# Last expert units in another order, and the final norm on two engines

**Trace summary.** One profiled execution on the slowest core, in us unless ns is written; L12 is line 12 of the kernel. 1 busy time (PEld: TensorE's weight loads), 2 busy tenths in 40 slices (PEclk: granted clock), 3 DMA queues, 4 the chain that ended last, 5 costly groups with the idle time before them and its releaser, 6 DMA issues.

```text
span 1300.8 us, 16319 instructions
## 1 busy us (share of the span) xinstructions
PE 1256.2 (97%) x6685; PEld 893.7 (69%) x6685; DVE 753.2 (58%) x726; ACT 599.6 (46%) x648; POOL 87.1 (7%) x94
## 2 busy tenths in 40 slices
PE   8999999998999799999999999999999999999996
PEld 6987999997987555666655666655566666566552
DVE  5996445445994754555555555555555555554443
ACT  5465433444463444555543444444445554344442
POOL 2510000000431200000000000000000000000000
PEclk8999999999999899999999999999999999999999
DMA  9523555553400799999999999999999999899991
GB/s 371 198 94 121 188 181 190 187 178 137 149 2 1 310 426 428 427 428 428 427 428 383 424 425 426 428 427 403 400 420 427 427 428 428 372 428 428 427 427 74
DMA packets 36165, 419.44 MB, mean 322 GB/s; under 512 B 5786, under 2 KB 6016, under 8 KB 6912
## 3 DMA queue, kind: packets, MB, share of 16 engines
q1 hardware_dynamic: 36096, 418.49, 78.5%
HBM read 417.43 MB, written 1.05 MB: 322 GB/s over the span
## 4 chain that ended last, share of the span: by engine, by line
PE 79%; DMA 9%; DVE 8%; ACT 2%; issue 1%; SPq 0%; POOL 0%; DVEq 0%; ACTq 0%
PE bank L1609 19%; PE bank L1629 12%; PE bank L1335 12%; PE bank L1615 10%; PE bank L1634 6%; DMA raw<-in_experts 5%; PE bank L1537 5%; PE bank L1321 4%; PE bank L1416 3%; DVE w_lo L1190 3%; DMA raw_more<-in_experts 3%; PE bank L1592 1%; ACT w_hi L725 1%; PE bank L1669 1%; PE bank L1663 1%
## 5 line engine op out<-in xcount | busy, mean ns | idle before, releaser
L1190 DVE TENSOR_TENSOR w_lo<-raw,w_hi 128x2048 fp32r<-128x2048 f32 x106 | 240.6, 2290 | 116.8 <-ACT w_hi L725 116.4
L725 ACT ACTIVATE w_hi<-raw 128x2048 fp32r<-128x2048 f32 x106 | 200.9, 1913 | 103.2 <-DMA raw<-in_experts 62.9
L1609 PE MATMUL bank<-w_hi,t_hi 128*128 128x512 f32 x448 | 180.8, 404 | 7.4 <-DVE w_lo L1190 7.4
L1190 DVE TENSOR_TENSOR w_lo<-raw_more,w_hi 128x2048 fp32r<-128x2048 f32 x62 | 141.0, 2291 | 72.8 <-ACT w_hi L725 72.4
L315 DVE TENSOR_TENSOR w_lo<-raw,w_hi 128x2048 fp32r<-128x2048 f32 x59 | 138.0, 2341 | 77.6 <-ACT w_hi L311 77.6
L1609 PE MATMUL bank<-w_hi,t_lo 128*128 128x512 f32 x448 | 177.3, 396 | 0.0
L1609 PE MATMUL bank<-w_lo,t_hi 128*128 128x512 f32 x448 | 177.2, 396 | 0.0
L725 ACT ACTIVATE w_hi<-raw_more 128x2048 fp32r<-128x2048 f32 x62 | 117.4, 1912 | 61.7 <-DMA raw_more<-in_experts 39.2
L311 ACT ACTIVATE w_hi<-raw 128x2048 fp32r<-128x2048 f32 x59 | 112.9, 1913 | 53.0 <-PE bank L1537 31.3
L1335 PE MATMUL bank<-t_hi,w_hi 128*128 128x256 f32 x416 | 119.3, 287 | 5.1 <-DVE t_lo L887 5.1
L1629 PE MATMUL bank<-raw,t_half 128*64 128x512 f32 x528 | 120.6, 595 | 0.0
(11 more groups left out here) (258 smaller groups left out, 1913.9 us busy)
## 6 DMA issues: line engine op xcount, KB each, us to landing
raw<-in_experts SPq DMA_DIRECT2D x102, 2048.0 KB, 14.5
raw_more<-in_experts SPq DMA_DIRECT2D x66, 2048.0 KB, 14.5
raw<-in_w_in SPq DMA_DIRECT2D x18, 1024.0 KB, 5.1
raw<-in_ffn_w_gate SPq DMA_DIRECT2D x11, 1024.0 KB, 4.9
raw<-in_ffn_w_up SPq DMA_DIRECT2D x11, 1024.0 KB, 4.8
raw<-in_ffn_w_down SPq DMA_DIRECT2D x11, 1024.0 KB, 4.9
raw<-in_w_out SPq DMA_DIRECT2D x8, 1024.0 KB, 4.9
const<-in_constants SPq DMA_DIRECT2D x1, 1308.0 KB, 11.8
```

The lines of the kernel that those rows point to most:

```text
L725: act.activation(w_hi[:, c % SPLIT, :], raw_slot(m), ACT.Copy).then_inc(hi_done, 1)
L1190: dve.tensor_tensor(w_lo[:, c % SPLIT, :], raw_slot(AT[FULL, s, block]), w_hi[:, c % SPLIT, :].bitcast(F32), ALU.subtract).then_inc(lo_don ...
L1609: ins = pe.matmul(bank[i][:, :], t, w[b][:, k, i, :], start=(block == 0 and k == 0 and (a, b) == (0, 0)), stop=(block == 3 and k == 1 and ...
```

**Starting point.**

| what | before |
|---|---|
| median of 3 runs | 1305.36 us (1305.12 to 1307.63) |
| profiled execution, its time | 1302.54 us |
| profiled execution, its span | 1300.8 us |
| PE, DVE, ACT busy | 97%, 58%, 46% |
| mean granted clock of TensorE | 0.991 |
| last gate and up unit of the full expert ends | about 1261.5 us |
| last gate and up unit of the half expert ends | about 1272.3 us |
| DMA, last two of 40 slices (32.5 us each) | 427 and 74 GB/s |
| last sum into x ends | 1292.9 us |
| last quarter of the norm ends | 1298.2 us |

**Reference program.**

```python
def moe(h, w_router, w_gate, w_up, w_down):
    ...
    y = jnp.zeros_like(t)
    for e in range(N_EXPERTS):
        y = y + gates[:, e:e + 1].astype(t.dtype) * swiglu(t, w_gate[e], w_up[e], w_down[e])
    return y.reshape(B, S, D)

def rmsnorm(x, g):
    xf = x.astype(jnp.float32)
    y = xf * lax.rsqrt(jnp.mean(xf * xf, axis=-1, keepdims=True) + EPS)
    return (y * g.astype(jnp.float32)).astype(x.dtype)
...
    return rmsnorm(x, final_norm_g)
```

**Patch.** The order of the last four units is full down, half gate and up, half down, in the loads, on ScalarE, VectorE and TensorE. Each quarter's full scatter is followed by its half scatter. x times the gain is formed on VectorE as each of three quarters comes, and ScalarE scales these by the inverse root; VectorE norms the fourth. The stores of these stand ahead of the branch, and inside the branch they are made again. The result goes to `final`, a view of two slots of the ring.

```diff
@@ -74,7 +74,8 @@
 def expert_plan():
 
     plan = [(role, *u) for s in range(STEPS) for role in (FULL, HALF) for u in step_units(s)]
-    return plan + [(role, *u) for role in (HALF, FULL) for u in step_units(STEPS)]
+    down = {role: [(role, *u) for u in step_units(STEPS)] for role in (FULL, HALF)}
+    return plan[:-2] + down[FULL] + plan[-2:] + down[HALF]
 
 
 PLAN = expert_plan()
@@ -217,6 +218,8 @@
             a, w = CONST[name]
             return const[:, a:a + w]
 
+        final = raw_more[:, 0, :].rearrange("p (t n) -> p t n", t=NT)
+
         ident, before, ones, mean = (const_ap(n) for n in ("ident", "before", "ones", "mean"))
 
 
@@ -232,7 +235,7 @@
         sq_summed, ms_done, rms_done = sem("sq_summed"), sem("ms_done"), sem("rms_done")
         h_normed = sem("h_normed")
         h_turned, t_hi_done, t_lo_done = sem("h_turned"), sem("t_hi_done"), sem("t_lo_done")
-        stored = sem("stored")
+        stored, gain_applied, act_normed = sem("stored"), sem("gain_applied"), sem("act_normed")
         PER_LAYER = dict(
             chan_loaded=16 * 5, chan_turned=1, chan_done=1, sinks_loaded=16, pw_loaded=16 * 4, pw_zeroed=1, gate_done=1,
             glu_done=1, z_copied=WIN_UNITS - 2, conv_done=NEAR_TAPS * NC_CH + 1, conv_mean=1, conv_centred=1, conv_squared=1,
@@ -432,6 +435,15 @@
                 sp.dma_start(raw_pair(m), two(experts_v, expert[r] * (ITEM // 2) + at_block)).then_inc(expert_loaded(m)[0], 16)
                 if m == RING:
                     sp.dma_start(gain_last[:, :], t_in["final_norm_g"].unsqueeze(0).broadcast_to([P, DM])).then_inc(last_gain_loaded, 16)
+            def quarter(v, q):
+                return v[:, q // 2, (q % 2) * 512:(q % 2 + 1) * 512]
+
+            for q in range(4):
+                if q < 3:
+                    sp.wait_ge(act_normed, q + 1)
+                else:
+                    sp.wait_ge(h_normed, 9)
+                sp.dma_start(quarter(out_v, q), quarter(final, q)).then_inc(stored, 16)
             sp.wait_ge(table_made, 1)
             sp.wait_ge(half_used, PAIRS * ITEM)
             sp.wait_ge(lo_done, OVER_BASE)
@@ -444,10 +456,11 @@
                         source = one(experts_v[:, :, n % 2, :], e[n % 2] * (ITEM // 2) + n // 2)
                         sp.wait_ge(lo_done, j * ITEM + (OVER_BASE + k - RAW + 1))
                         sp.dma_start(raw[:, k % RAW, :], source).then_inc(raw_loaded[k % RAW], 16)
-            for q in range(4):
-                sp.wait_ge(h_normed, 8 + q + 1)
-                half = slice((q % 2) * 512, (q % 2 + 1) * 512)
-                sp.dma_start(out_v[:, q // 2, half], h[:, q // 2, half]).then_inc(stored, 16)
+                sp.wait_ge(stored, 16 * 4)
+                for q in range(4):
+                    sp.wait_ge(h_normed, 9 + q + 1)
+                    sp.dma_start(quarter(out_v, q), quarter(final, q)).then_inc(stored, 16)
+                sp.wait_ge(stored, 16 * 8)
             sp.wait_ge(stored, 16 * 4)
 
 
@@ -543,6 +556,7 @@
                         pool.tensor_scalar(pick[:, t, 128:192], slots[:, 0:64], rank[:, t, b:b + 1], None,
                                            ALU.is_equal).then_inc(picks_made, 1)
 
+            inverse_rms(4)
             pool.wait_ge(table_made, 1)
             n_over = pool.value_load(table[0:1, 0:1], min_val=0, max_val=3)
             with pool.If(n_over > 0):
@@ -562,7 +576,7 @@
                     for t in range(NT):
                         pool.tensor_scalar(pick_g[:, t, 0:128], slots, mine[:, t:t + 1], mine[:, 2 + t:3 + t],
                                            ALU.is_equal, ALU.mult).then_inc(gate_picks_made, 1)
-            inverse_rms(4)
+                inverse_rms(5)
 
 
         @block.scalar
@@ -783,26 +797,38 @@
                     round_x(n + 1, i - 3, 3)
                 if s:
                     copy_half(s - 1)
-                if s + 1 < STEPS:
-                    for u in step_units(s + 1)[:2]:
-                        expert_hi(*u)
+                if s + 1 == STEPS:
+                    round_full(s)
+                for u in step_units(s + 1)[:2]:
+                    expert_hi(*u)
                 act_half_gate(s)
                 if s and i == 0:
                     copy_y_half(s - 1)
-            round_full(STEPS - 1)
             copy_half(STEPS - 1)
-            for u in step_units(STEPS):
-                expert_hi(*u)
+            copy_full(STEPS - 1)
             copy_y_half(STEPS - 1)
-            copy_full(STEPS - 1)
+
+            def square_quarter(q, first_sum, first_update):
+                act.wait_ge(sq_summed, first_sum + q)
+                act.wait_ge(x_updated, first_update + q + 1)
+                sum_squares(q // 2, q % 2, (q % 2) * 512, 512, gact[:, :])
 
             def last_squares(first_sum, first_update):
                 for q in range(4):
-                    act.wait_ge(sq_summed, first_sum + q)
-                    act.wait_ge(x_updated, first_update + q + 1)
-                    sum_squares(q // 2, q % 2, (q % 2) * 512, 512, gact[:, :])
-
-            last_squares(SUMMED[3], 12 + 4 * (PAIRS - 1))
+                    square_quarter(q, first_sum, first_update)
+
+            def scale_quarter(q):
+                act.wait_ge(gain_applied, q + 1)
+                act.wait_ge(rms_done, 8 + q // 2 + 1)
+                v = final[:, q // 2, (q % 2) * 512:(q % 2 + 1) * 512]
+                act.activation(v, v, ACT.Copy, scale=small[:, 2 + q // 2:3 + q // 2]).then_inc(act_normed, 1)
+
+            for q in range(3):
+                square_quarter(q, SUMMED[3], 12 + 4 * (PAIRS - 1))
+            scale_quarter(0)
+            square_quarter(3, SUMMED[3], 12 + 4 * (PAIRS - 1))
+            scale_quarter(1)
+            scale_quarter(2)
             act.wait_ge(table_made, 1)
             n_over = act.value_load(table[0:1, 0:1], min_val=0, max_val=3)
             with act.If(n_over > 0):
@@ -845,24 +871,24 @@
 
             def mean_square(n, t):
 
-                dve.wait_ge(sq_summed, (SUMMED[n - 1] if n else 0) + PARTS[n] * (t + 1))
+                if n < 5:
+                    dve.wait_ge(sq_summed, (SUMMED[n - 1] if n else 0) + PARTS[n] * (t + 1))
                 total = squares[:, t, 0:1]
-                if PARTS[n] > 1:
+                if n:
                     total = small[:, t:t + 1]
-                    link(dve.tensor_reduce(total, squares[:, t, 0:PARTS[n]], AX, ALU.add))
+                    link(dve.tensor_reduce(total, squares[:, t, 0:2], AX, ALU.add))
                 dve.tensor_scalar(small[:, 2 + t:3 + t], total, 1.0 / DM, EPS, ALU.mult, ALU.add).then_inc(ms_done, 1)
 
             def norm_rows(n, t):
 
                 dve.wait_ge(rms_done, 2 * n + t + 1)
-                if n < 4:
-                    dve.tensor_scalar(h[:, t, :], x[:, t, :], small[:, 2 + t:3 + t], None, ALU.mult).then_inc(h_normed, 1)
-                else:
-                    dve.wait_ge(last_gain_loaded, 16)
-                    for i in range(2):
-                        half = slice(i * 512, (i + 1) * 512)
-                        dve.scalar_tensor_tensor(out=h[:, t, half], in0=x[:, t, half], scalar=small[:, 2 + t:3 + t],
-                                                 in1=gain_last[:, half], op0=ALU.mult, op1=ALU.mult).then_inc(h_normed, 1)
+                dve.tensor_scalar(h[:, t, :], x[:, t, :], small[:, 2 + t:3 + t], None, ALU.mult).then_inc(h_normed, 1)
+
+            def last_norm(n, q):
+                t, half = q // 2, slice((q % 2) * 512, (q % 2 + 1) * 512)
+                dve.wait_ge(rms_done, 2 * n + t + 1)
+                dve.scalar_tensor_tensor(out=final[:, t, half], in0=x[:, t, half], scalar=small[:, 2 + t:3 + t],
+                                         in1=gain_last[:, half], op0=ALU.mult, op1=ALU.mult).then_inc(h_normed, 1)
 
             def update_and_norm(n, sums, made, made_before, last_made, updates):
 
@@ -1236,18 +1262,28 @@
                     add_scattered(n - 1, 3, 3)
                 if i > 2 and n + 1 < PAIRS:
                     rest_x(n + 1, i - 3, 3)
-                if s + 1 < STEPS:
-                    for u in step_units(s + 1)[:2]:
-                        expert_lo(*u)
+                if s + 1 == STEPS:
+                    rest_full(s)
+                for u in step_units(s + 1)[:2]:
+                    expert_lo(*u)
                 hid_of_half(s)
-            rest_full(STEPS - 1)
-            for u in step_units(STEPS):
-                expert_lo(*u)
             copy_full(STEPS - 1)
+
+            def apply_gain(q):
+                t, half = q // 2, slice((q % 2) * 512, (q % 2 + 1) * 512)
+                dve.wait_ge(x_updated, 12 + 4 * (PAIRS - 1) + q + 1)
+                dve.tensor_tensor(final[:, t, half], x[:, t, half], gain_last[:, half], ALU.mult).then_inc(gain_applied, 1)
+
+            dve.wait_ge(last_gain_loaded, 16)
             for q in range(4):
                 add_scattered(PAIRS - 1, q, FINAL_BANKS[q])
-
+                if q < 3:
```

(30 more changed lines are left out.)

**Predicted.** Past the loads, the prediction took the kernel as a chain over TensorE, ScalarE and VectorE. Waits -3.2, scatters +1.6, tail -2.0 and stores +0.3 gave about minus 3.3 us: 1302.0 us, range 1299.8 to 1304.2 us.

**Outcome.** About level: a run takes 0.2% less time than it did.

| what | before | after |
|---|---|---|
| median of 17 runs each | 1303.64 us (1302.51 to 1307.63) | 1301.68 us (1298.59 to 1305.01) |
| ratio after to before | | 0.998, 95% interval 0.9971 to 0.999 |
| profiled execution: its time, its span | 1302.54, 1300.8 us | 1301.73, 1300.0 us |
| PE, DVE, ACT busy | 97%, 58%, 46% | 97%, 58%, 46% |
| last gate and up unit of the full expert ends (T0) | 1261.5 us | 1262.5 us |

The change makes the kernel 0.2% faster: about 2.6 us by the ratio (1303.64 times 0.002), with an interval from 1.3 to 3.8 us; the two medians differ by 2.0 us. T0 is the last point that both orders share. It came 1.0 us later in the execution traced of after. Among the executions of one kernel the spans differ by up to 6.5 us (1296.7 to 1303.2 us over 17 of after), so T0 is where to start counting, and the two spans themselves are not what to compare.

What follows compares the result with a forecast made beforehand.

Steps and rivals of the forecast that it cites:

- The four waits of TensorE: After the last gate and up units, TensorE's 3.7 us of waits shrink to one of 0.47 us: minus 3.2 us.
- The start of VectorE's splits: VectorE's splits for the full down units, 4.49 us for two, start about 9 us earlier, by about 1268.
- Alternating the scatters: On TensorE, half scatters between full ones can't overlap and take 0.9 us each, not 0.5 us: plus 1.6 us.
- the last sum would come 1.6 us earlier: The last sum in x ends about 1.6 us earlier, from minus 3.2 us of waits and plus 1.6 us of scatters.
- From the sum to the last quarter: In the tail, from the last sum to the norm's last quarter: 3.3 us instead of 5.3 us, minus 2.0 us.
- the time from the sum to the reduction: In the tail, 1.6 us from sum to reduction, with the last square waiting some 0.6 us behind a ScalarE scaling.
- Two stores queueing: At the kernel's end, the last two stores queue: plus 0.3 us.
- The forecast way to the other side: Splits too late to close any gap, branches outliving the stores: only the scatters' 1.6 us left, 1307.0 us; slower 0.05.
- nothing ahead of the last units would move: Loads keep their issue conditions and their end, so nothing ahead of 1261 us moves.

**Why the prediction was right, and where its steps missed.**

Predicted were 1302.0 us and 3.3 us less than before; measured were 1301.68 us and 2.6 us less (1.3 to 3.8 us). The direction, the range and the size hold. Part of the closeness is luck. The forecast started from a median of 1305.36 us over 3 runs, and over 17 runs the kernel before had 1303.64 us; and the steps that it priced at minus 3.3 us came to minus 1.8 us in the traces, to which a clock effect was added that it did not know.

Main cause. The kernel is faster because TensorE no longer stands idle for 1.55 us ahead of the half down units, after which its clock fell in two of three traced executions of kernels in the old order, and because the part between the last scattered sum and the end of the norm fell from 5.3 to 2.8 us. The first is the part that the timed runs support: with the new order and scatters alone the kernel was 2.1 us faster (ratio 0.9984, interval 0.9971 to 0.9998), of which only 0.4 us is in the schedule of an undisturbed trace (38.9 against 39.3 us from the end of the full expert's last gate and up unit to the end), and the old kernel with its waits filled was 2.0 us faster. That the rest of these 2 us is the clock is read from the three traces and from the run with filled waits; the clock was not followed in each timed execution. The second is shown by the traces only: the new norm takes the 38.9 us of the new order down to 37.5 us, but by time 2.1 and 2.6 us can't be told apart, and the new norm without the new order took 2.0 us more (ratio 1.0015, interval 1.0003 to 1.0028).

- The four waits of TensorE (1.55, 0.47, 0.79 and 0.88 us) would shrink to one of 0.47 us, minus 3.2 us. Right: in the trace after, the full down units start at once, and only the 0.47 us is left. The start of VectorE's splits was misread: counted from the full expert's last gate and up unit they began 6.9 us earlier than before (8.7 against 15.7 us) and not about 9 us, and the first was done only 0.5 us before TensorE wanted it.
- Alternating the scatters would cost 1.6 us, as halves of 64 rows would no longer overlap. The mechanism was right, the size was off: it cost 2.8 us (8.5 us of scatters against 5.7 us). What the term left out is a cost at each change between 128-row and 64-row matmuls. A full scatter in a row of full ones takes 0.86 us and an alternating one 1.05 us, so 0.19 us a change; with two full and two half ones in turn the pair took 1.92 us (0.19 + 2 x 0.86) and 1.06 us (0.19 + 0.86). Six more changes make 1.1 us, on top of 1.7 us of lost overlap (4 times 0.43 us). The Trainium skill's page TensorEngine Tiling (Array Packing), section Tiling Modes, says that changing the tiling mode drains TensorE; the 0.19 us at each change agrees.
- So the last sum would come 1.6 us earlier. It came 0.4 us earlier.
- From the sum to the last quarter it would be 3.3 instead of 5.3 us. It was 2.8 us: 2.0 us less since VectorE has one quarter to norm behind the root instead of four, and 0.5 us less since the first reduction no longer stands behind a branch. The step that missed was the time from the sum to the reduction, 1.0 us instead of 1.6 us, mostly the 0.6 us that the last square would wait behind a scaling on ScalarE: the slow scatters bring the last sum so late that the scaling is nearly over (a wait of 0.25 us from 1293.53 to 1293.78 us). Where the scatters were reordered to two full and two half ones in turn, so that TensorE was done 2.5 us sooner, the same part took 3.3 us, as forecast.
- Two stores queueing would cost 0.3 us. It was 1.1 us: the last was issued 0.4 us after the norm's end, and the slowest store took 2.8 us to land instead of 2.1 us.
- These make minus 0.4, minus 2.5 and plus 1.1, minus 1.8 us in the traces, against the forecast's minus 3.3 us. Three sizes were off, two to the bad and one to the good.
- Not foreseen was what the other 0.8 us most likely are. In the kernel before, TensorE's clock was granted at 0.50 for some 3 us behind the waits of 1.55 and 0.47 us in a second trace of the same kernel, and the half down units took 5.35 instead of 3.65 us. The old kernel with dummy matmuls in those waits, and nothing else changed, had a full clock there in its trace and was 2.0 us faster (0.9985, interval 0.9973 to 0.9998). The trace that the forecast was read from had 1.00 there, so the forecast could not price it. The Trainium skill's page TensorE: Matmul & The Clock Gate, section Part 1: The HAM clock gate, says that the clock has a half-rate default state from which activity releases it; the stretches at 0.50 and 1.00 agree. How often the dip comes was not measured: two of three traces in the old order, no more. With it in two thirds of executions the old kernel would lose 1.1 us on average, an estimate from those traces, and the sum would be minus 2.9 us.
- The same working (the time of each trace at full clock, and 1.1 us more for the old order without dummies) against the kernel before gives minus 1.5 us for the new order alone (measured minus 2.1), plus 0.8 for the new norm alone (plus 2.0), minus 1.1 for the filled waits (minus 2.0), minus 3.4 for two full and two half scatters in turn (minus 2.7), and minus 1.8 for four full and then four half ones (measured nothing, minus 1.8 to plus 1.4). All lie within the measured intervals, the last at its very edge, so the account fits but its sizes are known to 1 or 2 us only.
- The forecast way to the other side, splits too late and branches that outlive the stores, did not come: the split of the first unit was ready when TensorE was, and SyncE waited 1.4 us for the stores after its branch.
- That nothing ahead of the last units would move can't be tested so finely: their start lay at 1259.5 to 1266.1 us in the four traces of the old order and at 1261.4 to 1265.3 us in the four of the new one. A small effect there is neither shown nor excluded.

What the forecast did not see either is that the new norm needs the new order. It took the three gains on VectorE as free. They are free here since alternating scatters bring a quarter each 2.11 us, more than the 1.33 us that VectorE needs for its sum and its gain. With quarters 0.86 us apart, in the old order, the last sum came 1.7 us later than before even after 1.6 us for the clock are taken off (34.7 - 1.6 against 31.4 us). And with four full scatters ahead of four half ones, 2.9 us less of work on TensorE, the last sum was 0.5 us later than in the changed kernel.

**What to carry to other kernels.**

Moving work on to an engine just ahead of the end was free here only as long as its pieces came further apart than the engine needed for each: compare the spacing of the producer (0.86 or 2.11 us) with the sum of the consumer's pieces (1.33 us). Don't alternate matmuls of 128 and 64 rows where neighbours of 64 rows could overlap: here it cost 0.19 us a change and 0.43 us for each lost overlap, but look first at who waits for them. And a wait of TensorE ahead of dense work can be worth more than its own length: here the clock fell behind one in two of three traces and cost 1.6 and 1.7 us. Read the granted clock in more than one execution before pricing such a wait.

**What the runs showed of the hardware.**

- The same kernel, traced twice, had TensorE's half down units at 3.65 us with a granted clock of 1.00 and at 5.35 us with 0.50 for some 3 us of them, behind the same waits of 1.55 and 0.47 us. With eight dummy matmuls in those waits it was 1.00 in the one trace taken.
- A change between 128-row and 64-row matmuls in float32 cost 0.19 us, as long as one load of 128 columns of weights (0.19 us). Between matmuls of the same rows that load is hidden: full scatter matmuls start 0.43 us apart with no gap. That the cost is the load standing bare was not tested by itself.
- Of two stores of 256 KB issued 0.4 us apart one took 2.1 us to land and the other 2.8 us; four issued 0.7 us apart took 2.0 to 2.1 us each.
